# Hybrid encoder block on 8 cores: the opening stage re-cut (rounds of squares, half tiles, dt in column groups), the first modulation sums moved, the first residual turned unnormalised

### What does this kernel compute?

```python
mod = (c @ ada_w[l] + ada_b[l])[:, None, :]
shift_mix, scale_mix, gate_mix, shift_mlp, scale_mlp, gate_mlp = jnp.split(mod, 6, axis=-1)
h = rms_norm(x, norm_mix_g[l]) * (1.0 + scale_mix) + shift_mix      # x is (1024 tokens, 1024)
(da_q, da_k, da_v, sw_q, sw_k, sw_v,
 ssm_z, ssm_xbc, ssm_dt, gate_logits) = _split(h @ w_in[l], IN_SPLITS)
# conv1d over ssm_xbc (4 taps), then SSD scan; dt = softplus(ssm_dt + bias), 16 heads
# differential attention, sliding-window attention, gated sum of the three branches
x = x + gate_mix * (merged @ w_out[l])
h = rms_norm(x, norm_mlp_g[l]) * (1.0 + scale_mlp) + shift_mlp
x = x + gate_mlp * (jnp.square(jax.nn.relu(h @ w_mlp1[l])) @ w_mlp2[l])
return rms_norm(x, final_norm_g)
```

### What does the change do?

- Squares go into three buffers, the eight tiles are summed in three groups (three, three and two tiles, the last in halves), and TensorE adds the groups in PSUM in three rounds of eight 128x128 matmuls against ones; the root is taken of that PSUM tile directly.
- The spread root is read from PSUM; x scaled, `h_hi` and `h_lo` are made in half tiles (512 tokens).
- dt: from `x_scaled` in plain fp32, four channel tiles at once in four column groups of the array, in two parts; the shift's share is a small matmul of its own, added as a bias when dt is copied.
- conv1 runs two tiles behind conv0; the four first `ada_pieces` are summed ahead of and behind conv0's epilogue; the epilogue of conv0 no longer splits further weights first.
- DMA order: weights 2 and 3 without a wait, the window table later. Some `w_lo` splits change between GpSimd and VectorE.
- x1 is turned unnormalised; its inverse root is spread by one matmul and multiplied in afterwards; the MLP gate's rows are spread after that.

```diff
-            sp.wait_ge(S["x_scaled"], KT)
-            sp.dma_start(maps[:, 0:2, :].rearrange("p a t -> p (a t)"), sw_tab).then_inc(S["sw_tab_in"], 16)
...
+            def square_round(i, src):
+                for c in range(NB):
+                    if c % 4 == 0:
+                        pe.wait_ge(*((S["sq_used"], 3 + i) if i < 2 else (S["sq_sum"], 1 + c // 4)))
+                    mm = pe.matmul(square_sums[:, c], src[:, c * P:(c + 1) * P], ones[:], start=i == 0 and c % 4 == 0,
+                                   stop=i == 2 and c % 4 == 3)
+                mm.then_inc(S["sq_fed"], 1)
...
-                        for a in (0, HALF):
-                            mm = pe.matmul(tr[0:2 * HEADS, a:a + HALF], w_dt[:, k].rearrange("p a h -> p (a h)"),
-                                           x[:, k, a:a + HALF], start=k == 0 and t == 0, stop=k == KT - 1 and t == 1)
+            def dt_part(b):
+                pe.wait_ge(S["x_scaled"], 2 * KT)
+                pe.wait_ge(S["wdt_in"], 16)
+                for a in (0, HALF):
+                    for i in range(MIX_GROUPS):
+                        k, g = b * MIX_GROUPS + i, 32 * i
+                        mm = pe.matmul(tr[g:g + 32, a:a + HALF], w_dt[:, k, :], area[:, k, a:a + HALF],
+                                       start=b == 0, stop=b == 1, tile_position=(0, g))
...
             for k in range(KT):
-                if k + 2 < KT:
-                    mix_rows(k + 2)
+                if k == KT - 1:
+                    dt_part(0)
                 columns_job("conv0", whole, window_ready, range(k, k + 1))
-                if k + 2 < KT:
-                    mix_turn(k + 2)
-                columns_job("conv1", whole, None, range(k, k + 1))
-                dt_window(range(k, k + 1))
+                if k + LOOK < KT:
+                    mix_rows(k + LOOK)
+                if k >= CONV_LAG:
+                    columns_job("conv1", whole, None, range(k - CONV_LAG, k - CONV_LAG + 1))
+                if k + LOOK < KT:
+                    mix_turn(k + LOOK)
+            columns_job("conv1", whole, None, range(KT - CONV_LAG, KT))
+            dt_shifts()
+            dt_part(1)
             columns_job("conv2", whole, None, first_half)
...
             def tap(i):
                 name = f"conv{i}"
-                hi_to(name)
+                if i:
+                    hi_to(name)
...
             def x_scaled(k):
                 dve.wait_ge(S["mix_gain"], k + 1)
-                stt(out=area[:, k, :], in0=area[:, k, :], scalar=a_mix[:, k:k + 1], in1=rstd, op0=ALU.mult, op1=ALU.mult
-                    ).then_inc(S["x_scaled"], 1)
+                for n in range(2):
+                    half = slice(n * HALF, (n + 1) * HALF)
+                    dve.wait_ge(S["root_spread"], n + 1)
+                    stt(out=area[:, k, half], in0=area[:, k, half], scalar=a_mix[:, k:k + 1], in1=rstd[:, half],
+                        op0=ALU.mult, op1=ALU.mult).then_inc(S["x_scaled"], 1)
...
+            ada_after("start", ADA_FIRST // 2)
             conv(0)
+            ada_after("start", ADA_FIRST // 2)
             conv(1)
-            ada_after("conv1")
...
-            spread_job("rows_mlp", 40)
             buffer_free("turn_x1")
             for j in range(KT):
-                pe.wait_ge(S["x1_norm"], j // 4 + 1)
-                mm = pe.transpose(result("turn_x1")[:, j * P:(j + 1) * P], area[:, 4, j * P:(j + 1) * P], id_)
+                pe.wait_ge(S["x1_ready"], j // 4 + 1)
+                mm = pe.transpose(result("turn_x1")[:, j * P:(j + 1) * P], residual_rows[:, j * P:(j + 1) * P], id_)
...
+            pe.matmul(x1_rstd, sums[:, 5:6].to_broadcast([P, P]), id_, start=True, stop=True).then_inc(S["root_spread"], 1)
+            for k in range(KT):
+                mm = pe.matmul(tr[:, k * P:(k + 1) * P], mod[:, 40 + k:41 + k].to_broadcast([P, P]), id_, start=True, stop=True)
+            mm.then_inc(S["rows_spread"], 1)
```

More of the change, by code:

```diff
@@ L65 @@
              + [("rows_mix", [])]
-             + [(f"out{h}", [f"out{h}{i}" for i in range(4)]) for h in range(2)] + [("rows_mlp", [])]
-             + [("turn_x1", [])]
+             + [(f"out{h}", [f"out{h}{i}" for i in range(4)]) for h in range(2)] + [("turn_x1", [])]
              + [(f"up{j}", [f"up{j}{i}" for i in range(4)]) for j in range(8)]
@@ L103 @@
 MIX_GROUPS = 4
-ADA_AFTER = {"conv1": 4, "conv2": 2, "conv3": 3, "conv4": 2, "conv5": 3, "conv6": 2, "conv7": 2, "C": 2, "conv8": 2, "conv9": 2,
+CONV_LAG = 2
+LOOK = 2
+ADA_FIRST = 4
+ADA_AFTER = {"conv2": 2, "conv3": 3, "conv4": 2, "conv5": 3, "conv6": 2, "conv7": 2, "C": 2, "conv8": 2, "conv9": 2,
              "k0": 2, "gate_c0": 2, "k1": 2, "gate_c1": 2}
 MODS = 6 * KT
+DVE_UNITS = ("swkv1", "q1", "q3")
 def lo_on_pool(n):
-    if n < 2:
+    if n < 2 or UNITS[n] in DVE_UNITS:
         return False
-    if UNIT["branch_c00"] <= n < UNIT["up00"]:
+    if UNIT["branch_c00"] <= n < UNIT["up10"]:
         return False
@@ L227, in build @@
         mod_columns = ms[:, 2 * P:2 * P + MODS]
-        rstd = maps[:, 0, :]
-        mix_buffers = [swb[:], bias[:], raw[:, 2], raw[:, 3]] + [ring[:, n] for n in range(ADA_RING)]
+        rstd = tr[:]
+        x1_rstd = st[:, 0:P]
+        square_sums = acc[1][:].rearrange("p (c x) -> p c x", c=NB)
+        squares = [maps[:, 0], maps[:, 1], xtok[:]]
+        partial_sums = [maps[:, 2], gates[:, 2]]
+        w_dt = ybuf[:, HALF:HALF + 2 * KT * HEADS].rearrange("p (k h) -> p k h", k=KT)
+        dt_shift_sum = st[:, HALF - 1:HALF]
+        mix_buffers = [swb[:], bias[:], gates[:, 0], gates[:, 1]] + [ring[:, n] for n in range(ADA_RING)]
         S = {}
-        for name in """par_in con_in lam_in wdt_in x_in0 x_in1 x_in2 x_in3 x_in4 x_in5 x_in6 x_in7
+        for name in """par_in id_in con_in lam_in wdt_in x_in0 x_in1 x_in2 x_in3 x_in4 x_in5 x_in6 x_in7
             mix_in0 mix_in1 mix_in2 mix_in3 mix_in4 mix_in5 mix_in6 mix_in7 raw_in0 raw_in1 raw_in2 raw_in3
@@ L321, in ada_piece, with x_tiles, weights @@
                 sp.dma_start(ring[:, slot, :], ada_in[p]).then_inc(ada_s[slot], 16)
-            sp.dma_start(par[:], par_in).then_inc(S["par_in"], 16)
-            for k in range(KT):
-                sp.dma_start(area[:, k, :], x_in[k]).then_inc(x_in_s[k], 16)
-            sp.dma_start(con[:], con_in).then_inc(S["con_in"], 16)
-            sp.dma_start(ybuf[:, 0:4 * HD], lam_in).then_inc(S["lam_in"], 16)
[L328 to L335, removed]
-            sp.wait_ge(S["x_scaled"], KT)
-            sp.dma_start(maps[:, 0:2, :].rearrange("p a t -> p (a t)"), sw_tab).then_inc(S["sw_tab_in"], 16)
-            piece = 0
+            def x_tiles(ks):
+                for k in ks:
+                    sp.dma_start(area[:, k, :], x_in[k]).then_inc(x_in_s[k], 16)
+            def weights(n):
+                sp.dma_start(raw_unit(n), w_in[n]).then_inc(raw_loaded(n)[0], 16)
+            x_tiles(range(0, 4))
+            sp.dma_start(par[:], par_in).then_inc(S["par_in"], 16)
+            sp.dma_start(con[:, K_ID:K_ID + P], con_in[:, K_ID:K_ID + P]).then_inc(S["id_in"], 16)
+            x_tiles(range(4, KT))
+            for q in range(MIX_PIECES):
+                mix_piece(q)
+                if q in (1, 5):
+                    weights(q // 4)
+                if q == 7:
+                    sp.dma_start(con[:, P:K_ALL], con_in[:, P:K_ALL]).then_inc(S["con_in"], 16)
+                    sp.dma_start(ybuf[:, HALF:HALF + 2 * KT * HEADS], dt_in).then_inc(S["wdt_in"], 16)
+            weights(2)
+            weights(3)
+            sp.dma_start(ybuf[:, 0:4 * HD], lam_in).then_inc(S["lam_in"], 16)
+            for piece in range(ADA_FIRST):
+                ada_piece(piece)
+            piece = ADA_FIRST
             due = {LAST_UNIT[name] + RAW + SPLIT - 1: count for name, count in ADA_AFTER.items()}
@@ L454, in mix_turn @@
                 mm.then_inc(S["mix_cols"], 1)
+            def square_round(i, src):
[5 more added lines that the diff above has]
+                mm.then_inc(S["sq_fed"], 1)
             pe.wait_ge(S["ready"], 2)
[L457 to L460, removed]
+            for i in range(3):
+                square_round(i, partial_sums[i % 2])
             pe.wait_ge(S["par_in"], 16)
@@ L911, in root_of_sum @@
                 act.activation(dst, second, ACT.Sqrt, bias=sums[:, 2:3], scale=1.0 / D).then_inc(signal, 1)
+            freed_by = {3: 1, 4: 1, 5: 2, 6: 3, 7: 4}
             for k in range(KT):
                 act.wait_ge(x_in_s[k], 16)
-                if k >= 2:
-                    act.wait_ge(S["sq_used"], k - 1)
-                act.activation(maps[:, k % 2, :], area[:, k, :], ACT.Square).then_inc(S["sq_ready"], 1)
+                if k in freed_by:
+                    act.wait_ge(S["sq_used"], freed_by[k])
+                act.activation(squares[k % 3], area[:, k, :], ACT.Square).then_inc(S["sq_ready"], 1)
             def mix_taken(j):
@@ L929, in next_hi @@
                 split[0] += 1
```

(124 more changed lines are left out.)

98 lines of the change are left out of this document (36 added, 62 removed).

### What does the profiler show before the change?

The page is one execution under the profiler, slowest core; times in us unless marked ns, Lnnn a source line. Parts: engine busy times, 40 slices in busy tenths (PEclk is TensorE's granted clock), DMA queues, the critical chain, the costliest instruction groups (busy, mean ns, idle before and its releaser), DMA issues.

```text
span 574.1 us, 7085 instructions; the slowest of 8 cores (561.4 to 574.1 us)
## 1 busy us (share of the span) xinstructions
PE 509.5 (89%) x2738; PEld 416.8 (73%) x2738; DVE 413.8 (72%) x431; ACT 286.9 (50%) x374; POOL 166.3 (29%) x66
## 2 busy tenths in 40 slices
PE   0479949999999999899999999999978788898985
PEld 0457738788888978788888887777857577676764
DVE  2555567848885885947568635379796879999985
ACT  4342332462322415356425467368854677777762
POOL 0000060345361333921311013011000235456553
PEclk9989989799999999999999999999988979999998
DMA  8993175356464452545675117266799758888960
GB/s 244 326 331 104 66 249 183 111 192 211 146 219 147 146 175 82 186 148 174 229 269 177 68 38 222 70 238 244 227 284 358 257 172 289 299 280 306 345 217 37
DMA packets 32145, 115.79 MB, mean 202 GB/s; under 512 B 3568, under 2 KB 4080, under 8 KB 31984
## 3 DMA queue, kind: packets, MB, share of 16 engines
q1 hardware_dynamic: 31104, 111.93, 57.5%
q10 hardware_dynamic: 1008, 3.41, 1.8%
HBM read 114.80 MB, written 0.52 MB: 201 GB/s over the span
## 4 chain that ended last, share of the span: by engine, by line
PE 61%; DVE 23%; DMA 5%; POOL 4%; ACT 3%; issue 2%; SPq 1%; ACTq 0%; DVEq 0%
PE acc L398 22%; PE acc L417 17%; DVE w_lo L1255 10%; PE acc L730 8%; POOL w_lo L365 4%; DMA area<-x_t 2%; DMA ring<-ada_pieces 2%; PE st L498 2%; DMA raw<-w_stream 2%; PE st L441 1%; DVE ring L1752 1%; PE st L763 1%; ACT w_hi L887 1%; DVE ring L1302 1%; PE st L426 1%
## 5 line engine op out<-in xcount | busy, mean ns | idle before, releaser
L365 POOL TENSOR_TENSOR w_lo<-raw,w_hi 128x1024 fp32r<-128x1024 f32 x48 | 127.4, 2668 | 311.1 <-ACT w_hi L887 311.1
L887 ACT ACTIVATE w_hi<-raw 128x1024 fp32r<-128x1024 f32 x100 | 104.6, 1058 | 54.3 <-PE acc L417 21.8
L417 PE MATMUL acc<-w_hi,h_hi 128*128 128x512 f32 x256 | 106.4, 416 | 19.0 <-DVE w_lo L1255 8.2
L417 PE MATMUL acc<-w_hi,h_lo 128*128 128x512 f32 x256 | 102.3, 399 | 0.0
L417 PE MATMUL acc<-w_lo,h_hi 128*128 128x512 f32 x256 | 102.0, 399 | 0.0
L1255 DVE TENSOR_TENSOR w_lo<-raw,w_hi 128x1024 fp32r<-128x1024 f32 x52 | 75.8, 1478 | 29.7 <-ACT w_hi L887 29.4
L398 PE MATMUL acc<-h_hi,w_hi 128*128 128x512 f32 (+1 forms) x240 | 78.5, 404 | 10.7 <-DVE area L1374 7.2
L417 PEld LDWEIGHTS acc<-w_hi,h_hi 128*128 128x128 f32 x256 | 49.5, 193 | 36.1 <-issue 15.3
L398 PE MATMUL acc<-h_lo,w_hi 128*128 128x512 f32 (+1 forms) x240 | 75.4, 391 | 0.0
L398 PE MATMUL acc<-h_hi,w_lo 128*128 128x512 f32 (+1 forms) x240 | 75.3, 390 | 0.0
L398 PEld LDWEIGHTS acc<-h_hi,w_hi 128*128 128x128 f32 x240 | 44.8, 195 | 20.3 <-DVE area L1374 7.8
(11 more groups left out here) (281 smaller groups left out, 738.0 us busy)
## 6 DMA issues: line engine op xcount, KB each, us to landing
raw<-w_stream SPq DMA_DIRECT2D x100, 512.0 KB, 5.2
ring<-ada_pieces SPq DMA_DIRECT2D x32, 512.0 KB, 5.5
area<-w_stream SPq DMA_DIRECT2D x30, 512.0 KB, 5.6
maps<-w_stream SPq DMA_DIRECT2D x16, 512.0 KB, 6.5
area<-x_t SPq DMA_DIRECT2D x8, 512.0 KB, 10.2
ring<-mix_pieces SPq DMA_DIRECT2D x8, 512.0 KB, 13.8
swb<-w_stream SPq DMA_DIRECT2D x8, 512.0 KB, 6.0
raw<-mix_pieces SPq DMA_DIRECT2D x4, 512.0 KB, 13.2
```

The lines of the kernel that those rows point to most:

```text
L365: pool.tensor_tensor(w_lo[:, n % SPLIT], raw_unit(n), w_hi[:, n % SPLIT].bitcast(F32), ALU.subtract).then_inc(S["lo_pool"], 1)
L417: mm = pe.matmul(result(name)[:, 0:HALF], tile_of(x, k), wt[:, n % SPLIT, w], start=i == 0 and kk == 0 and t == 0, stop=n == units[-1] and ...
L887: act.activation(w_hi[:, n % SPLIT], raw_unit(n), ACT.Copy).then_inc(S["hi_ready"], 1)
```

### How fast was the old version?

| | before |
|---|---|
| median of 3 runs | 574.13 us (573.46 to 576.9) |
| profiled execution, its own time | 576.12 us |
| span of its slowest core | 574.1 us (cores 561.4 to 574.1) |
| PE busy | 509.5 us (89%) |
| DVE / ACT / POOL busy | 413.8 / 286.9 / 166.3 us |
| granted TensorE clock, core 7 (shown) | 0.969 |
| mean DMA rate | 202 GB/s |

### Did it help?

Run time went down by 1.6%.

Over the undisturbed runs the changed kernel took 0.9844 of the time of the kernel before (95% interval 0.981 to 0.9879): 565.2 and 566.0 us against a median of 574.5, about 9 us less. Three of its five runs, near 586 us, had the cores of one die or of both at a lower clock; they are left out, and so the plain median of five is no measure.

A forecast was written before the change was run, and what follows sets the result against it. TensorE was taken to bound the kernel nearly everywhere (509.5 us busy of 574.1). Terms 2 + 3 - 1.5 + 6.5 + 0.5 = 10.5 us, less half a microsecond for VectorE's extra splits, gave 564 us, range 559 to 571.

The forecast's parts named there:

- the start: Opening up to the first product: only the copies out of PSUM and half of each VectorE step fall away, 2 us.
- the rounds: Channel-tile rounds: dt's 7.4 us replaced by 4 us in column groups, net gain 3 us; waiting for VectorE gives back 1.5.
- the hole ahead of conv2: conv2's 7.2 us wait for conv0's epilogue: the epilogue, about 5 us, runs under conv1's tiles and dt, 6.5 us gained.
- most is kept to the end: After the opening TensorE stays the limit, so most of 10.5 us is kept, less half a microsecond for VectorE's extra splits.
- The first residual: The 2.3 us wait at the first residual becomes shorter, but the gate rows move into that stretch: 0.5 us gained.
- The way to no gain that was named: Half tiles reading PSUM make VectorE set rounds at 5.4 us or more; conv1's lagging tiles and dt add on: 575 us.

### Why was the prediction right, and where its steps were not?

The time, predicted as 564 us, came out at 565 to 566 us, within the range. That it came so close is in part luck: the start was put 4.5 us too low, the rounds 1.8 and the hole ahead of conv2 2.4 us too high, and a loss of 5 us within swq and swkv was put at half a microsecond.

**The cause of the outcome.** Two things made the kernel 9 us faster. First, conv0's first product starts 6.5 us earlier (36.9 to 30.4 us, median of the cores), and the wait for conv0's epilogue ahead of conv2 is 3.1 us and not 7.2, so conv2 starts 9.8 us earlier. Second, the first four modulation pieces are loaded at 52.8 us, where they were issued at 84.4, so that VectorE is done with them when the chain of steps that turns dt into decays comes, and the gain reaches z0, the first row product (10.6 us there). With all four sums behind conv1's epilogue, z0 started at 100.8 us with the early load and at 109.4 with a late one, and the ratio to the kernel before was 0.978 (0.972 to 0.9845) and 0.990 (0.9863 to 0.993). The changed kernel, which keeps two sums ahead of conv0's epilogue, has 105.9 and 0.984. Against the two stands one loss: 5 us between swq and q, two later products, from a weight split moved from GpSimd to VectorE. With it moved back q started 5.6 us earlier and up0, the MLP's first product, 1.7 us; the kernel's time (563.2 to 567.6 us) was not clear of the changed kernel's (565.2 and 566.0).

**The start (predicted 2 us, measured 6.5): the mechanism was incomplete.** The prediction held that the last round of squares costs as much as the one sum before, and that only copies fall away. On the cores that the profiles show (the slowest of each) the work was earlier by 1.4 us at the end of the squares, by 3.6 at the end of the root's spread, and by 5.6 when the first tile was scaled. Up to the spread it is TensorE's own pace: the last round of squares took 2.52 us, where the one sum took 3.55, the sums of the modulation rows 1.1 in place of 1.9, and the spread 2.05 in place of 3.38. With one round of squares in place of three, the round took 3.75 and the row sums 1.9 us again, and the first product was 2.8 us later (0.6 of it from a later last addition). The spread, however, took 2.34 us in that run too, so about 1 us of its 1.3 us has another cause, which was not isolated. The Trainium skill ("TensorE: Matmul & The Clock Gate", Part 1, What's actually happening) has the array idle at 1.2 GHz until activity releases 2.4 GHz. The two durations of the same spread would fit that, but the granted clock reads 1.00 over this stretch in all three kernels, so the clock is inferred here and not shown. The rest, 2.0 us, is the order: before, the scaling of tile 0 stood behind tile 1's gain, 2.1 us later than its own. This share was read from the trace and not run by itself.

**The rounds (predicted net 1.5 us, measured none).** That dt in column groups costs 4 us was right: its two parts take 1.92 and 1.90 us. A steady round fell from 5.37 to 4.41 us. But from the first product to the end of conv1 and dt it is 40.3 us, where it was 40.0. The filling of the pipeline was mis-sized. The first two rounds, with conv0 alone, take 10.05 us; before, with conv1 and dt in them, they took 12.08. TensorE idles 1.0 us there for the next tile's rows (before, not at all). And it runs at half clock for 6.8 us from 32.8 us on, having stood idle for 1.9 and then 0.9 us before; in the kernel before it was 3.4 us from 36.7 on. The windows of PE on the shown cores (length, busy time and count, granted clock, DMA share, GB/s), before and then changed:

```profile
32.00:36.00 4.00, 1.62 (x36) 1.00 1.04 342
36.00:40.00 4.00, 2.83 (x8) 0.59 0.99 339
```

```profile
32.00:36.00 4.00, 3.50 (x39) 0.60 0.99 296
36.00:40.00 4.00, 4.00 (x24) 0.55 1.01 362
```

From the first product on, half clock cost 3.4 us, and 1.5 before. With the idle 1.0 us that is 2.9 us given back, where the prediction took off 1.5; it had no term for the clock. The work itself shrank by 2.6 us, near the 3 that it named.

**The hole ahead of conv2 (predicted 6.5 us of 7.2, measured 4.1).** It was right that conv0's epilogue can run under conv1's last tiles. But two modulation sums were put ahead of it, on VectorE, and took 6.8 us there (62.81 to 69.59) while GpSimd split weights. Moved behind, they let conv2 start 2.7 us earlier, at once after dt.

**That the hole is worth its length was wrong.** The prediction added 6.5 us to the sum as if TensorE alone set the pace from there. In the kernel before with only this hole shortened, conv2 started 4.2 us earlier, and the kernel took 1.0046 of its time: VectorE idled 5.9 us for the modulation pieces, and the dt chain behind them started at 99.6 us (98.4 before). With the pieces loaded early as well it took 0.9958. The prediction took in the wait next to the stage and not the next one, for VectorE's dt chain ahead of the cumulative sums, whose 1.4 us looked harmless. That wait had its own cost: after it the clock fell to half in four of the eight cores, among them the two slowest, and these four took 17.5 to 19.4 us from conv3's start to z0 where the others took 14.5. In the changed kernel all eight take 14.5, which is why the slowest core gained 12.0 us at z0 and the median 10.6.

**That most is kept to the end was half right.** Half a microsecond was set aside for VectorE's extra splits; they cost 5 us at q. Of the 5.6 us that q gained with the three splits on GpSimd again, 1.4 were lost within q, as GpSimd holds q up, and 1.7 were left at up0.

**The first residual (predicted 0.5 us).** From out's last parts to up0 it is 13.0 us, and was 14.2: 1.2 us (median of the cores). It was not run by itself.

**The way to no gain that was named** (VectorE sets a round of 5.4 us) didn't come: on VectorE the half tiles take 0.70 us each, and a steady round stays TensorE's.

### What carries over to other kernels?

Before a hole on the busiest engine is counted as gain, follow the helper engine behind it to its next date: here 4.2 us taken out of a hole of 7 were worth nothing until a load far up in the same queue was moved. A load that waits in order behind others which wait for buffers is late for a reason that the wait's row doesn't show; the issue time in the timeline does. And a short wait of TensorE may cost more than its length (waits of 1.2 to 1.4 us made a stage 3.1 to 4.9 us longer in four cores), so read the granted clock in the windows behind it.

### What did the runs show of the hardware?

GpSimd's splits slow VectorE far more than I had counted with. The same step of a modulation sum on VectorE (128x512, fp32) takes 0.75 us alone and 2.7 to 2.8 us while GpSimd subtracts; a state's input (128x896) 1.09 us alone and up to 3.3 us beside it; a lambda product over 64 columns 2.4 us in the kernel before, beside GpSimd, and 0.22 us where GpSimd rests. The conv steps, one of whose two tensors comes from PSUM, are not slowed: 1.28 us each, beside GpSimd (80.4 us in the kernel before) and alone. The Trainium skill ("GPSIMD Engine Reference", Specifications) names contention of the two at SBUF for VectorE's instructions with two SBUF inputs; these rows agree, and give its size here.

In the MLP, from 460 to 560 us, the granted clock was 0.80 to 0.81 in all eight cores of the changed kernel's profiled execution; in that of the kernel before it was 0.79 to 0.81 in two, and 0.97 or more in six. From up0 to the last product it is 106.5 us against 104.9 (medians of the cores), though TensorE waited less for VectorE's splits (8.2 us over the kernel before, now 1.8, on the cores shown). The profiled executions of the changed kernel with one round of squares, with the sums behind, with the splits on GpSimd and with late loads had 0.91 to 0.99 there and took 105.1 to 105.3 us. So about 1.2 us of what their spans differ from the changed kernel's come with this clock. What brings the lower clock was not studied.
